# Where SBUF operands begin: H, the split weights and two operand pairs at multiples of 512 bytes

## The chip, the cores and the metric

One NeuronCore of a Trainium2 chip runs the whole program in one launch. The metric is the device time of one execution in microseconds (us), and lower is better. Beside it stands the profile of one execution: its span runs from the first to the last instruction of the core.

## The reference

A hybrid layer and a two-layer decoder over 256 tokens of width 1024, all in float32. Cut to what matters here, nearly all of its arithmetic is dense products of a 256-row activation with large weight matrices:

```python
# first block
h = rms_norm(x, norm_g) * (1.0 + scale) + shift
... = split(h @ w_in)                      # 1024 x 3724: four attention branches
term = sigmoid(h @ w_merge[i]) * (yi @ w_br[i])
x = x + gate * (merged @ w_out)
# second block, for each of two layers
x = x + conv_or_diff_attention(rms_norm(x))            # w_pw1, w_pw2 / w_q, w_k, w_v, w_o
x = x + memory_cross_attention(rms_norm(x), mem)       # w_q, w_k, w_v, w_o
x = x + (silu(h @ w_gate) * (h @ w_up)) @ w_down       # 1024 x 2816, twice, and 2816 x 1024
```

## The kernel before

The five engines have one instruction stream each, written out by hand in a fixed order, with semaphores between them. A plan lists all weights in the order of use, in chunks of at most four 128-row tiles by 512 columns (8 KB in each partition). SyncE loads a chunk into one of four buffers `w_raw`. Nothing but the buffers' release holds the loads back.

A float32 product is made of three products in the float32r type: each operand is split into a high part (its rounding to float32r) and a low part (the rest). For weights, ScalarE writes `w_high` (`act_split`, L553) and VectorE writes `w_low = w_raw - w_high` (`vec_split`, L563), in three buffers each. An activation is split once into an operand pair, and there are five kinds of these:

- `H`, one pair of [128, 8, 256], reused for every normalised input of a projection
- `hidden`, the feed-forward's inner activation (22 tiles of 256 tokens)
- `o_mem`, the output of the memory attention, ahead of its output projection
- `mem`, the memory tokens, for keys and values of both layers
- `y_op`, the gated outputs of the four branches

TensorE computes with a stationary operand (LDWEIGHTS, 128 columns; "PEld" in the profile) and a moving operand that streams through (MATMUL). Two functions write the split products.

`pe_block` (its matmul is L629) goes through a chunk and issues low x high, high x low and high x high for each tile. With tokens as the product's rows, the stationary operand is a 128-token slice of the activation and the moving one is 512 columns of `w_high` or `w_low`. With features as rows it is the other way round: 128 columns of the weights are stationary, and the 256 tokens of the activation move. In a row of the profile the moving operand is named first, so `product<-w_high,H` has weights moving, and `product<-H,w_high` has H moving.

`pe_apart` is used for the feed-forward's gate and up products. It issues a pair: `w_high` stationary under the high and low parts of H in one matmul of 2 x 256 columns (L666; the two runs of 256 lie 8,192 bytes apart), and `w_low` stationary under the high part, 256 columns (L668).

Other products stay in plain float32. The program's list has one matmul for each of these, and the trace has two passes for it: the convolution's second projection (L2443), the depthwise convolution as diagonals (L2467), attention scores and the like. Transposes (L691, L776 and others) are single passes of 128 columns.

All buffers lie in one arena of SBUF. `sb` places a tensor at the next free byte of each partition, rounded to 32 bytes; `layout`, `layout_branches` and `layout_second` call it in turn, so what a tensor begins at follows from the sizes ahead of it. The arena's first byte is 16,512. Where the operands of the split products begin, as remainders:

| tensor | begins at byte | mod 512 | mod 64 |
|---|---|---|---|
| H (high, and low 8,192 further) | 46,112 | 32 | 32 |
| w_raw, w_high, w_low (10 buffers, 8,192 each) | 62,496 to 136,224 | 32 | 32 |
| hidden high, low | 147,360 and 169,888 | 416 | 32 |
| o_mem high, low | 184,224 and 192,416 | 416 | 32 |
| y_op (four) | 204,032 and on | 256 | 0 |
| mem high, low | 212,288 and 220,480 | 320 | 0 |
| X, HN | 18,624 and 26,816 | 192 | 0 |

A slice of 128 or 512 float32 columns is 512 or 2,048 bytes long, so slices of these tensors keep the remainder, but for the chunks of `w_in` that are 396 columns wide.

Of the kernel before, what the change touches and what calls it, by code (L numbers as in the profile page):

```python
# [14 lines left out]
P = 128  # L15
D = 1024
S = 256
NT = S // P
# [11 lines left out]
FF = 2816  # L30
FT = FF // P
CK, CN = 4, 512
RMS_EPS, LN_EPS = 1e-6, 1e-5
NEG = -1e30
TINY = 1e-30
# [7 lines left out]
N_VECTOR_ROWS = sum(n for *_, n in VECTORS.values())  # L43
# [8 lines left out]
COMMON = {"ident": (0, 128), "ones": (128, 128), "causal": (256, 256), "invfreq": (512, 8), "half": (520, 8)}  # L52
COMMON_W = 528
# [224 lines left out]
class Kernel:  # L278
# [21 lines left out]
    def sb(self, name, shape, dt=F32, at=None):  # L300
# [3 lines left out]
            assert self.at <= self.limit, (name, self.at)  # L304
        return self.nc.alloc_sbuf_tensor_at(name, list(shape), dt, offset=at)

    def pair(self, name, tiles, n=S, at=None):
        step = 4 * tiles * n
        return tuple(self.sb(f"{name}_{part}", [P, tiles, n], F32R, None if at is None else at + i * step)[:, :, :]
                     for i, part in enumerate(("high", "low")))  # L310
# [43 lines left out]
    def layout(self):  # L354
        w = self.w
        self.limit = self.top - 4 * FIRST_W
        self.common = self.sb("common", [P, COMMON_W])
        self.ident, self.ones, self.causal, self.invfreq, self.half = (
            self.common[:, at:at + n] for at, n in (COMMON[name] for name in ("ident", "ones", "causal", "invfreq", "half")))
        self.X, self.HN = self.sb("X", [P, NT, D]), self.sb("HN", [P, NT, D])  # L360
        self.gains_at = self.at
        self.gains = [self.sb(f"gain{i}", [P, D]) for i in range(2)]
        self.stats, self.stat_at, self.st = self.sb("stats", [P, 728]), 0, {}
        self.whole_conv = self.sb("whole_conv", [P, KT, S], at=self.at + 4 * KT * S)
        parts = self.sb("H", [P, 2, KT, S], F32R)
        h = parts[:, 0, :, :], parts[:, 1, :, :], parts[:, :, :, :]
        names = ["first", "merged", "conv", "ln", "mem0", "ffn0", "kv", "q", "att", "mem1", "ffn1"]
        ops = {name: Operand(name, h, before) for before, name in zip([None, *names], names)}
        self.H_first, self.H_merged, self.H_conv, self.H_ln, self.H_kv, self.H_q, self.H_att = (
            ops[name] for name in ("first", "merged", "conv", "ln", "kv", "q", "att"))  # L370
        self.H_mem, self.H_ffn = ([ops[f"{name}{layer}"] for layer in range(2)] for name in ("mem", "ffn"))
        self.w_raw = [self.sb(f"w_raw{i}", [P, CK * CN]) for i in range(self.N_RAW)]
        self.w_first = [self.sb(f"w_first{i}", [P, CK * CN], at=self.at + 4 * CK * CN * i) for i in range(self.N_SPLIT)]
        self.w_high = [self.sb(f"w_high{i}", [P, CK * CN], F32R) for i in range(self.N_SPLIT)]
        self.w_low = [self.sb(f"w_low{i}", [P, CK * CN], F32R) for i in range(self.N_SPLIT)]
        self.vector_rows, self.vector_cols = self.sb("vector_rows", [N_VECTOR_ROWS, P]), self.sb("vector_cols", [P, N_VECTOR_ROWS])
        at, self.vcol = 0, {}
        for name, (*_, n) in VECTORS.items():
            self.vcol[name] = self.vector_cols[:, at:at + n]
            at += n  # L380
        self.two_roots, self.neg_lam, self.c_silu = self.stat("two roots", 2 * NT), self.stat("neg lambda", 1), self.stat("c silu", KT)
        for name in ("cos", "sin", "cos angle", "sin angle"):
            self.stat(name, NT * ROT // 2)

        def bank(name):
            return self.ctx.enter_context(self.nc.psum_tensor(name, [P, 512], F32))
        self.product = Ring("product", [bank(f"product{i}") for i in range(4)])
        self.small = Ring("small", [bank(f"small{i}") for i in range(4)])
        common_end = self.at
        self.layout_condition()  # L390
        self.at = self.after_gate
        self.layout_branches()
        self.limit = self.top - 8 * KT * S
        self.mem_op = Operand("mem", self.pair("mem", KT, at=self.limit))
        self.at = common_end
        self.layout_second()
        self.norms = {
            ("mem", 0): Norm(self, "mem0", self.H_mem[0]), ("ffn", 0): Norm(self, "ffn0", self.H_ffn[0]), ("after", 0): Norm(self, "kv", self.H_kv),
            ("q", 1): Norm(self, "q", self.H_q, "kv"), ("mem", 1): Norm(self, "mem1", self.H_mem[1]), ("ffn", 1): Norm(self, "ffn1", self.H_ffn[1]),
            ("after", 1): Norm(self, "final"),  # L400
        }
# [35 lines left out]
    def layout_second(self):  # L437
        self.junk = self.sb("junk", [P, CN])
        after_junk = self.at
        self.rotated = self.ring("rotated", 2, [P, 4 * DH * ROT // 2])  # L440
        self.mem_keys, self.mem_values = self.sb("mem_keys", [P, KT, S]), self.sb("mem_values", [P, NT, D])
        after_kv = self.at
        self.conv_in, self.conv_out = self.sb("conv_in", [P, KT, TAPS - 1 + S]), self.sb("conv_out", [P, KT, S])
        self.taps, self.tap_rows = self.sb("taps", [P, KT, TAPS]), self.sb("tap_rows", [TAPS, D])
        self.glu, self.diagonals = self.ring("glu", 2, [P, 2, S]), self.ring("diagonal", 4, [P, 4, P])
        self.mean_of, self.diag_root = self.sb("mean_of", [P, P]), self.sb("diag_root", [P, NT, P])
        self.variance = self.sb("ln_variance", [P, S])
        self.at = after_kv
        self.vals, self.attended = self.sb("vals", [P, NT, D]), self.sb("attended", [P, NT, D])
        self.q_t, self.k_t = self.sb("q_t", [P, DH, S]), self.sb("k_t", [P, DH, S])  # L450
        self.diff_rings = self.ring("drows", 4, [P, 512]), self.ring("dturned", 2, [P, 512])
        self.at = after_kv
        self.memory_rings = self.ring("mrows", 3, [P, 512]), self.ring("mturned", 2, [P, 512])
        self.q_mem = self.sb("q_mem", [P, KT, S])
        o = self.pair("o_mem", KT)
        self.o_mem = [Operand(f"o_mem{layer}", o) for layer in range(2)]
        self.at = after_junk
        hidden = self.pair("hidden", FT)
        self.hidden = [Operand(f"hidden{layer}", hidden) for layer in range(2)]
        self.mids = self.ring("mid", 2, [P, CK, S])  # L460
        self.up_sums = [self.sb(f"up_sums{b}", [P, 2, S]) for b in range(2)]
        self.ffn_diagonal, self.ffn_roots = self.sb("ffn_diagonal", [P, NT, P]), self.sb("ffn_roots", [P, S])
        self.positions, self.lambda_rows = self.sb("positions", [P, NT], I32), self.sb("lambda_rows", [P, 4, HD])
# [2752 lines left out]
```

## Time and profile before

| | |
|---|---|
| time, median of 3 runs | 1140.58 us (1140.39 to 1140.60) |
| span of the profiled execution | 1136.0 us |
| median less the span | 4.6 us |
| TensorE busy | 1106.3 us, 97% of the span |
| VectorE, ScalarE, GpSimd busy | 67%, 48%, 4% |
| granted TensorE clock, mean over the span | 0.998 |
| share of TensorE in the chain of work that ended last | 91% |
| mean DMA rate | 172 GB/s |

The profiled execution's own time is not recorded apart from its span; the 4.6 us between the span and the median are taken as what lies around it. Matmuls are pipelined in the profile: a row gives each one's time from its start to the end of its own pipeline, which overlaps the next. How fast TensorE really goes is seen in how far apart the matmuls start, so a stretch of one kind, divided by the number that start in it, is the figure to read. Where a window is asked for, its count also takes in matmuls that are still draining at its left edge: one where the columns are 512 wide, two where they are 256 wide.

### The profile page before, as it was taken

What the parts mean: (1) busy time and instruction counts of PE and PEld (TensorE: products, weight loads), DVE (VectorE), ACT (ScalarE), POOL (GpSimd) and SP (SyncE); (2) the same over time, 40 slices, a digit from 0 to 9 for tenths busy, and PEclk for the clock granted to TensorE, in tenths of its full rate; (3) what the DMA queues carried; (4) which work ended last, traced back from release to release, by engine and by line L of the source; (5) the groups of instructions that cost most, each with busy time, mean ns of one, the idle gap of its engine ahead of it and who ended that gap; (6) DMA issues with size and microseconds to landing.
All of it is one profiled execution on the core that took longest, in us unless ns stands there. A gap on an engine that the chain in (4) does not pass through costs nothing.

```text
span 1136.0 us, 15034 instructions
## 1 busy us (share of the span) xinstructions
PE 1106.3 (97%) x6141; PEld 951.5 (84%) x6141; DVE 759.4 (67%) x1049; ACT 549.2 (48%) x782; POOL 49.2 (4%) x82
## 2 busy tenths in 40 slices
PE   3999999999999999999999999999999999999997
PEld 3689978787898887988988988788988989888886
DVE  4637676865679997545688845556967545778642
ACT  2347654344350446655444544556765545444442
POOL 3021000000010000001000000000011000000000
PEclk9999999999999999999999999999999999999999
DMA  9965354755665405534655555544445335555450
GB/s 322 352 192 167 129 189 146 269 177 168 220 172 156 141 4 183 185 112 146 178 176 175 192 196 190 178 170 149 148 149 183 127 116 186 186 185 186 162 171 38
DMA packets 118358, 195.08 MB, mean 172 GB/s; under 512 B 6297, under 2 KB 39217, under 8 KB 118288
## 3 DMA queue, kind: packets, MB, share of 16 engines
q1 hardware_dynamic: 115728, 187.51, 49.7%
q0 software_dynamic: 2560, 6.60, 2.1%
q8 instruction: 48, 0.79, 0.3%
q14 instruction: 22, 0.18, 0.0%
HBM read 193.04 MB, written 1.05 MB: 171 GB/s over the span
## 4 chain that ended last, share of the span: by engine, by line
PE 91%; DVE 4%; ACT 2%; DMA 1%; issue 1%; POOL 1%; SPq 0%; ACTq 0%; DVEq 0%; POOLq 0%
PE product L629 56%; PE product L666 5%; PE small L666 5%; PE product L2443 5%; PE product L668 3%; PE small L668 3%; PE small L2467 2%; PE product L931 2%; ACT w_high L553 1%; PE small L776 1%; PE small L2008 1%; DMA w_raw<-in_w_ada 1%; PE small L691 1%; PE small L1378 1%; PE small L2029 1%
## 5 line engine op out<-in xcount | busy, mean ns | idle before, releaser
L563 DVE TENSOR_TENSOR w_low<-w_raw,w_high 128x2048 fp32r<-128x2048 f32 (+3 forms) x160 | 349.9, 2190 | 181.8 <-ACT w_high L553 180.2
L553 ACT ACTIVATE w_high<-w_raw 128x2048 fp32r<-128x2048 f32 (+3 forms) x160 | 292.9, 1832 | 187.2 <-PE product L629 151.0
L629 PE MATMUL product<-w_high,H 128*128 128x512 f32 (+2 forms) x736 | 239.5, 393 | 0.0
L629 PEld LDWEIGHTS product<-w_high,H 128*128 128x128 f32 x736 | 137.9, 188 | 28.5 <-issue 2.2
L629 PE MATMUL product<-H,w_high 128*128 128x256 f32 x816 | 154.0, 286 | 0.2 <-ACT queries_keys L1025 0.2
L629 PE MATMUL product<-w_low,H 128*128 128x512 f32 (+2 forms) x368 | 142.4, 387 | 0.0
L629 PEld LDWEIGHTS product<-H,w_high 128*128 128x128 f32 x816 | 128.9, 191 | 2.2 <-issue 1.3
L629 PE MATMUL product<-H,w_low 128*128 128x256 f32 x408 | 115.7, 284 | 0.0
L666 PE MATMUL product<-H,w_high 128*128 128x512 f32 x256 | 90.8, 399 | 0.0
L666 PE MATMUL small<-H,w_high 128*128 128x512 f32 x256 | 90.8, 399 | 0.0
L629 PEld LDWEIGHTS product<-w_low,H 128*128 128x128 f32 x368 | 69.3, 188 | 11.8 <-issue 0.2
L629 PEld LDWEIGHTS product<-H,w_low 128*128 128x128 f32 x408 | 78.0, 191 | 0.3
L2611 DVE SCALAR_TENSOR_TENSOR conv_out<-conv_in,taps,conv_out 128x256 f32<-128x256 f32 x179 | 73.9, 479 | 0.9
L668 PE MATMUL product<-H,w_low 128*128 128x256 f32 x256 | 71.9, 281 | 0.0
L668 PE MATMUL small<-H,w_low 128*128 128x256 f32 x256 | 71.9, 281 | 0.0
L629 PE MATMUL product<-w_high,hidden_low 128*128 128x512 f32 x176 | 69.5, 395 | 0.0
L629 PE MATMUL product<-w_low,hidden_high 128*128 128x512 f32 x176 | 69.4, 395 | 0.0
L629 PE MATMUL product<-w_high,hidden_high 128*128 128x512 f32 x176 | 69.4, 395 | 0.0
L666 PEld LDWEIGHTS small<-H,w_high 128*128 128x128 f32 x256 | 48.1, 188 | 12.1
L666 PEld LDWEIGHTS product<-H,w_high 128*128 128x128 f32 x256 | 48.1, 188 | 12.0
L2443 PE MATMUL product<-whole_conv,w_raw 128*128 128x256 f32 x256 | 55.5, 379 | 0.0
L2443 PEld LDWEIGHTS product<-whole_conv,w_raw 128*128 128x128 f32 x256 | 48.6, 190 | 6.6
(394 smaller groups left out, 1736.4 us busy)
## 6 DMA issues: line engine op xcount, KB each, us to landing
w_raw<-in_ffn_w_gate SPq DMA_DIRECT2D x20, 1024.0 KB, 5.1
w_raw<-in_ffn_w_up SPq DMA_DIRECT2D x20, 1024.0 KB, 5.1
w_raw<-in_ffn_w_down SPq DMA_DIRECT2D x20, 1024.0 KB, 5.0
w_raw<-in_w_merge SPq DMA_DIRECT2D x16, 1024.0 KB, 5.1
w_raw<-in_w_ada SPq DMA_DIRECT2D x16, 512.0 KB, 9.8
w_raw<-in_mem_w_k SPq DMA_DIRECT2D x8, 1024.0 KB, 5.0
w_raw<-in_mem_w_v SPq DMA_DIRECT2D x8, 1024.0 KB, 5.1
w_raw<-in_conv_w_pw SPq DMA_DIRECT2D x16, 512.0 KB, 5.2
```

What stands on the lines that cost most here:

```text
L553: k.act.eng.activation(chunk_view(k, k.w_high[j], i), raw_of(k, i), ACT.Copy).then_inc(*k.act.tells("weights_high", ("weights high", i)))
L563: k.vec.eng.tensor_tensor(low, raw, high.bitcast(F32), ALU.subtract).then_inc(*k.vec.tells("weights_low", ("weights low", i)))
L629: mm = pe.eng.matmul(bank[:, off:off + wide], a, r, start=b not in started, stop=True, skip_group_check=True)
L666: pe.eng.matmul(bank[:, :].rearrange("p (i n) -> p i n", n=S), high[:, j, column], x.parts[:, :, first + j, :], start=first + j == 0, stop ...
L668: mm = pe.eng.matmul(bank[:, 0:S], low[:, j, column], x.high[:, first + j, :], start=False, stop=True, skip_group_check=True)
L691: tr = k.pe.eng.transpose(bank[:, i * P:(i + 1) * P], src[:, c:c + P], k.ident)
L776: tr = k.pe.eng.transpose(bank[:, j * S + t * P:j * S + (t + 1) * P], k.X[:, t, c:c + P], k.ident)
L931: mm = pe.eng.matmul(bank[:, off:off + wide], a, r, start=(name, b) not in begun, stop=True, skip_group_check=True)
L1378: mm = pe.eng.matmul(scores[:, i * nk:(i + 1) * nk], q[:, h, t * P:(t + 1) * P], kk_of(h)[:, 0:nk], start=i == 0, stop=True, skip_group_ch ...
L2443: mm = pe.eng.matmul(bank[:, half * S:(half + 1) * S], raw[:, kt, half * P:(half + 1) * P], k.whole_conv[:, kt, :], start=kt + half == 0, ...
L2467: mm = pe.eng.matmul(bank[:, 0:S], slot[:, i, :], k.conv_in[:, f, tap:tap + S], start=tap in (0, VEC_TAPS) and i == 0, stop=tap == TAPS - 1)
L2611: V.eng.scalar_tensor_tensor(y[:, f, :], src, wt, y[:, f, :], ALU.mult, ALU.add).then_inc(*V.tells("taps_vec", ("conv out", f)))
```

## The change

No instruction is added, taken away or moved: all 8,254 instructions of the five engines stand in the same order with the same shapes, operands and semaphores. What changes is the byte at which tensors begin. A new method `to_line` advances the allocator to the next multiple of 512. `layout` puts the small `vector_cols` first, goes to a line, and then places H and the weight buffers, all of which are multiples of 512 long. X, HN, the gains, the constants and the statistics follow. In `layout_second`, `o_mem` and `hidden` begin at a line too. `mem` and `y_op` stay where they are.

```diff
+LINE = 512
...
+    def to_line(self, past=0):
+
+        self.at += (past - self.at) % LINE
+
...
     def layout(self):
         w = self.w
         self.limit = self.top - 4 * FIRST_W
-        self.common = self.sb("common", [P, COMMON_W])
-        self.ident, self.ones, self.causal, self.invfreq, self.half = (
-            self.common[:, at:at + n] for at, n in (COMMON[name] for name in ("ident", "ones", "causal", "invfreq", "half")))
-        self.X, self.HN = self.sb("X", [P, NT, D]), self.sb("HN", [P, NT, D])
-        self.gains_at = self.at
-        self.gains = [self.sb(f"gain{i}", [P, D]) for i in range(2)]
-        self.stats, self.stat_at, self.st = self.sb("stats", [P, 728]), 0, {}
+        self.vector_cols = self.sb("vector_cols", [P, N_VECTOR_ROWS])
+        self.to_line()
         self.whole_conv = self.sb("whole_conv", [P, KT, S], at=self.at + 4 * KT * S)
         parts = self.sb("H", [P, 2, KT, S], F32R)
...
         self.w_low = [self.sb(f"w_low{i}", [P, CK * CN], F32R) for i in range(self.N_SPLIT)]
-        self.vector_rows, self.vector_cols = self.sb("vector_rows", [N_VECTOR_ROWS, P]), self.sb("vector_cols", [P, N_VECTOR_ROWS])
+        self.X, self.HN = self.sb("X", [P, NT, D]), self.sb("HN", [P, NT, D])
+        self.gains_at = self.at
+        self.gains = [self.sb(f"gain{i}", [P, D]) for i in range(2)]
+        self.common = self.sb("common", [P, COMMON_W])
...
+        self.stats, self.stat_at, self.st = self.sb("stats", [P, 728]), 0, {}
+        self.vector_rows = self.sb("vector_rows", [N_VECTOR_ROWS, P])
...
         self.q_mem = self.sb("q_mem", [P, KT, S])
+        self.to_line()
         o = self.pair("o_mem", KT)
...
         self.at = after_junk
+        self.to_line()
         hidden = self.pair("hidden", FT)
```

After it, H (16,896), the weight buffers (33,280 to 107,008), hidden (147,456 and 169,984) and o_mem (184,320 and 192,512) all begin at 0 mod 512; y_op and mem stay at 256 and 320, X and HN go from 192 to 0, and the statistics from 192 to 64.

## Rows read from the trace of the kernel before

**Rows 1.** The page: busy time (share of the span) of each engine, clock by slices.

```profile
PE 1106.3 (97%) x6141; PEld 951.5 (84%) x6141; DVE 759.4 (67%) x1049; ACT 549.2 (48%) x782; POOL 49.2 (4%) x82
...
PEclk9999999999999999999999999999999999999999
...
PE 91%; DVE 4%; ACT 2%; DMA 1%; issue 1%; POOL 1%; SPq 0%; ACTq 0%; DVEq 0%; POOLq 0%
```

**Rows 2.** TensorE in windows: length, busy (count), clock, DMA share, GB/s.

```profile
237.54:248.20 10.66, 10.66 (x48) 1.00 0.51 176
276.55:281.91 5.36, 5.36 (x24) 1.00 0.48 185
415.23:420.35 5.12, 5.12 (x23) 1.00 0.00 0
515.41:524.96 9.55, 9.55 (x42) 1.00 0.40 135
1067.94:1129.03 61.09, 61.09 (x265) 1.00 0.31 104
954.57:965.84 11.27, 11.27 (x96) 1.00 0.52 183
553.88:644.20 90.32, 90.32 (x513) 1.00 0.57 187
```

**Rows 3.** Timeline of TensorE: mem moving, first and last (start us, us).

```profile
287.65 0.28 PE L629 MATMUL product<-mem_high,w_low 128*128 128x256 f32 x1
...
290.10 0.28 PE L629 MATMUL product<-mem_high,w_low 128*128 128x256 f32 x1
```

**Rows 4.** Chain of work that ended last: plain float32 passes, transposes (start us, us).

```profile
332.08 55.45 PE product L2443 x256
...
284.36 0.44 PE small L691 x4
```

**Rows 5.** TensorE's groups by line and form: count, busy us, mean ns.

```profile
L629 PE MATMUL product<-w_high,H 128*128 128x512 f32 x672 | 220.5, 397 | 0.0
L629 PE MATMUL product<-H,w_high 128*128 128x256 f32 x816 | 154.0, 286 | 0.2 <-ACT queries_keys L1025 0.2
L629 PE MATMUL product<-w_low,H 128*128 128x512 f32 x336 | 131.6, 392 | 0.0
L629 PE MATMUL product<-H,w_low 128*128 128x256 f32 x408 | 115.7, 284 | 0.0
L666 PE MATMUL product<-H,w_high 128*128 128x512 f32 x256 | 90.8, 399 | 0.0
L668 PE MATMUL product<-H,w_low 128*128 128x256 f32 x256 | 71.9, 281 | 0.0
L629 PE MATMUL product<-w_high,hidden_low 128*128 128x512 f32 x176 | 69.5, 395 | 0.0
L629 PE MATMUL product<-w_high,mem_low 128*128 128x512 f32 x64 | 26.2, 410 | 0.0
L629 PE MATMUL product<-w_high,o_mem_high 128*128 128x512 f32 x64 | 26.0, 406 | 0.0
L629 PE MATMUL product<-w_high,y_op_low 128*128 128x512 f32 x32 | 13.6, 423 | 0.0
```

**Rows 6.** Costliest groups and waits of VectorE and ScalarE (waiter <- releaser, us, times, longest).

```profile
L563 DVE TENSOR_TENSOR w_low<-w_raw,w_high 128x2048 fp32r<-128x2048 f32 (+3 forms) x160 | 349.9, 2190 | 181.8 <-ACT w_high L553 180.2
L553 ACT ACTIVATE w_high<-w_raw 128x2048 fp32r<-128x2048 f32 (+3 forms) x160 | 292.9, 1832 | 187.2 <-PE product L629 151.0
...
PE small L880 <- DVE gain L579: 8.6, 1, 8.6
```

**Rows 7.** All engines, feed-forward's gate and up: length, busy of PE, PEld, DVE, ACT, POOL.

```profile
554.31:643.99 89.68, 89.68 (x510) 77.71 (x509) 71.65 (x91) 42.78 (x37) 0.00 (x0) 1.00 0.57 188
```

**Rows 8.** DMA: GB/s by slices, time to landing, and the chain's longest piece.

```profile
GB/s 322 352 192 167 129 189 146 269 177 168 220 172 156 141 4 183 185 112 146 178 176 175 192 196 190 178 170 149 148 149 183 127 116 186 186 185 186 162 171 38
...
w_raw<-in_ffn_w_gate SPq DMA_DIRECT2D x20, 1024.0 KB, 5.1
...
3.64 10.17 DMA w_raw<-in_w_ada
```

More of the change, by code:

```diff
@@ L375, in layout @@
         self.w_low = [self.sb(f"w_low{i}", [P, CK * CN], F32R) for i in range(self.N_SPLIT)]
-        self.vector_rows, self.vector_cols = self.sb("vector_rows", [N_VECTOR_ROWS, P]), self.sb("vector_cols", [P, N_VECTOR_ROWS])
+        self.X, self.HN = self.sb("X", [P, NT, D]), self.sb("HN", [P, NT, D])
+        self.gains_at = self.at
+        self.gains = [self.sb(f"gain{i}", [P, D]) for i in range(2)]
+        self.common = self.sb("common", [P, COMMON_W])
+        self.ident, self.ones, self.causal, self.invfreq, self.half = (
+            self.common[:, at:at + n] for at, n in (COMMON[name] for name in ("ident", "ones", "causal", "invfreq", "half")))
+        self.stats, self.stat_at, self.st = self.sb("stats", [P, 728]), 0, {}
+        self.vector_rows = self.sb("vector_rows", [N_VECTOR_ROWS, P])
         at, self.vcol = 0, {}
```

## The prediction

> **What bounds the kernel now.** I read the page first. TensorE is busy for 97% of the span, its clock is granted in full in every slice (the 2.4 GHz level), and it holds 91% of the chain that ended last [rows 1]. No other engine comes near. So the time is the sum of what TensorE takes per matmul, and a change that touches no instruction can only matter if it alters that figure, or a transfer that TensorE waits for.
>
> The second view is TensorE in short windows of one kind of matmul each, with the busy time divided by the matmuls that start in the window [rows 2]. The reader is to compare these periods with what the columns would take at one cycle of the 2.4 GHz clock each, which all of them are a little above: 213.3 ns for 512 columns and 106.7 ns for 256. In the order of the rows:
>
> - weights moving, H stationary: 10.66 us for 47, 226.8 ns
> - weights moving, y_op stationary: 5.36 us for 23, 233.0 ns
> - weights moving, mem stationary: 5.12 us for 22, 232.7 ns
> - weights moving, o_mem stationary: 9.55 us for 41, 232.9 ns
> - weights moving, hidden stationary: 61.09 us for 263, 232.3 ns (the two that drain at the left edge are 256 wide)
> - H moving, 256 columns: 11.27 us for 94, 119.9 ns
> - the feed-forward's pair, three runs of 256 columns in two matmuls: 90.32 us for 511 matmuls, 353.5 ns a pair
>
> The timeline adds mem moving, 256 columns: 21 starts in 2.45 us, 116.7 ns [rows 3].
>
> Three things stand out. Every one of these is 10 to 34 ns over its columns, though the engine never idles. Second, the same moving tile goes by at 226.8 or at 233 ns according to which tensor is stationary, and the row for mem has no DMA traffic at all (share 0.00), so it isn't traffic: what differs between H, y_op, mem, o_mem and hidden is where they begin. Third, the plain float32 passes show no such loss: 55.45 us for 256 is 216.6 ns for 256 columns, 3.3 ns above two cycles a column (213.3 ns), and a transpose takes 110 ns [rows 4].
>
> **The change, part by part.** Removed and added instructions: none. All that can change is a cost per matmul, so I look for a rule in the periods.
>
> All excesses are near multiples of 6.67 ns, the time of 16 columns, or 64 bytes of float32. H stationary: 13.5 ns, two steps. y_op, mem, o_mem, hidden stationary: 19.0 to 19.7 ns, three. H moving: 13.2 ns, two. The pair: 353.5 - 320.0 = 33.5 ns, five, for two matmuls and three runs. Mem moving: 10.0 ns, one and a half. My reading: one step belongs to each run of the moving operand that begins 32 bytes into a block of 64, because such a run touches 17 blocks instead of 16 (33 instead of 32). A second belongs to each matmul. A third, or part of one, comes where the stationary tile begins at another remainder of 512 than the moving one. This gives the pair 3 + 2 = 5 steps, as found. Mem is the one moving operand that begins at a multiple of 64, and it alone is below two steps. The plain passes, at two cycles a column, would have room for a part-filled block.
>
> The Trainium skill, "SBUF — State Buffer", section "Specifications (TRN2)", gives 16-byte lines within which accesses run at full rate; by that rule alone a start at 32 is as good as one at 0, and the sum would be zero; no run here settles it, since no float32r product has both tiles at a multiple of 64. Its page "TensorE: Matmul & The Clock Gate", section "Part 2: What happens when you issue a matmul", says that loading the next weights takes no read bandwidth from the running matmul. The trace disagrees with this one: 226.8 against 233 ns with the same moving tile.
>
> Price of the first step, for a run that begins 32 past a multiple of 64 and will begin at one. The trace has no float32r run with both operands so placed, so I bound it. From below: H moving less mem moving, 119.9 - 116.7 = 3.2 ns, or 8 cycles of 2.4 GHz (3.3 ns). From above: every excess goes, down to the levels of rows 4. I take 6.67 ns, one step, because mem moving carries an unlike stationary tile, which costs 5 to 6 ns where weights move, and so hides part of its advantage.
>
> Counts [rows 5]; where a tensor has three groups of equal count, one is shown.
>
> - weights moving: H stationary 672 + 336, hidden 3 x 176, mem and o_mem 3 x 64 each, y_op 3 x 32. Together 2,016 runs x 6.67 ns = 13.4 us
> - H moving, 256 columns: 816 + 408, and L668 2 x 256 (the row shown has a twin in the other set of banks). 1,736 runs = 11.6 us
> - H moving, L666: 2 x 256 matmuls of two runs. 1,024 runs = 6.8 us
> - narrower chunks of w_in, 96 matmuls: 0.6 us
> - mem moving, 384 matmuls: its start doesn't change, nothing
>
> That is 32.4 us. Then the third step: hidden and o_mem come to the weights' remainder. 528 x (232.3 - 226.8) = 2.9 us and 192 x (232.9 - 226.8) = 1.2 us, together 4.1 us. For mem and y_op the difference of remainders goes from 288 to 320 and from 224 to 256; all unlike starts measured (224, 288 and 384 apart) lie within 0.7 ns of each other, so nothing. Sum 36.5 us.
>
> What lies beside it. ScalarE's and VectorE's splits now read and write tiles at line starts; I cost that at nothing, because ScalarE waits for TensorE in the split (151.0 us in all) and VectorE for ScalarE [rows 6]. Without that cover, 1% on the 349.9 us of `w_low` would be 3.5 us. When TensorE gets faster, what is late next? In the gate and up products a chunk takes 16 pairs, 5.66 us now and 5.33 us then; VectorE is busy for 71.65 of 89.68 us there, 80%, and would come to 85% [rows 7]. The loads move 1 MB per chunk in 5.1 us each, with four buffers, at 185 to 190 GB/s; the first slices show 322 and 352 GB/s, so there is room [rows 8]. The splits and loads stay hidden.
>
> DMA: the destinations of all weights move by 32 bytes modulo 64. Only the start waits for DMA, 10.17 us of the chain [rows 8], after which TensorE waits 8.6 us for VectorE's sums [rows 6]. Between 322 and 352 GB/s lie 9%, so as an estimate from these rows under 1 us either way; I take zero. The moved X, HN and statistics began at multiples of 64 already.
>
> I take off half a microsecond for places where a branch's softmax, not TensorE, sets the pace: 36 us. The span goes from 1136.0 to 1100.0 us. With the 4.6 us outside it the time is 1104.6 us, 3.2% below the median. A measurement of this kernel tells 0.2%, 2.3 us, from no change.
>
> **The rivals.**
>
> Likeliest, chance 0.62: as above. Its own range: with 3.3 ns for each of 4,872 runs, 16.1 + 4.1 = 20 us, 1120 us; if the second step goes as well and everything comes down to rows 4, about 10 ns on the 1,008, 1,224 and 96, 27 on the 512 pairs, 16 on the 1,008 with other stationary tiles and 7 on mem moving, 56 us, 1085 us.
>
> Only the difference counts, chance 0.13. If a matmul sees only how far its two tiles lie apart modulo 512, H and the weights, both at 32 before and both at 0 after, gain nothing, and hidden and o_mem gain their 4.1 us: 1136.5 us. For it: the one contrast with the same moving tile (226.8 against 233) is of this kind. Against it: mem moving has unlike remainders and is yet faster than H moving.
>
> Nothing changes, chance 0.15: 1140.6 us. The excess would be a fixed price of the float32r type, and the contrast between stationary tensors would come from their place further up. For it: 13.2 to 13.5 ns are found at 256 and at 512 columns alike, as a fixed price would be. The 16-byte lines of the Trainium skill's page "SBUF — State Buffer" (section "Specifications (TRN2)") end here too. Against it: the 3.3 ns of mem moving.
>
> Slower, chance 0.10: a stationary tile that begins on a multiple of 64 costs a step by itself. The two that do so now, y_op and mem, are among the dearest rows (233.0 and 232.7), and the only cheap one begins at 32. If H and the weights as stationary tiles lose 6.1 ns in the 1,008 and 1,736 matmuls and the 512 pairs' wide ones, and the moving operand gains nothing, that is 3,256 x 6.1 = 20 us, and the time is 1160 us. It decides as soon as weights moving under H come out above 227 ns. Against it: hidden and o_mem begin 32 past a multiple of 64, as H does, and are as dear as mem.
>
> **How the numbers follow.** Faster by over 0.2%: the likeliest and the second case, 0.75. Within 0.2%: 0.15. Slower: 0.10. The range reaches from 1090 to 1141 us: up to "nothing changes", since without it a quarter would be left out, and down to 1090, a little short of the 1085 that needs every second step to vanish; the slower case stays outside. The likeliest case's own range is 1085 to 1120 us.
>
> **What would show it.** In the same windows of the changed kernel: weights moving under H and under hidden 220 ns, under o_mem 220, under mem and y_op 226 to 227; H moving 113.3 ns; the pair 333 ns; mem moving 116.7, the plain passes 216.6 and transposes 110, all three unchanged. H moving at 116.7 would mean the lower price. Only hidden and o_mem at 227, with all else as before, would be the second case. TensorE's idle time should stay near 30 us; if it grows by more than 5 us in the feed-forward, the splits or the loads have become late and the sum is too large. The prediction is wrong if the periods under H stay at 226.8 ns, or if they fall and the span doesn't follow.

## The result and the profile after

The changed kernel takes 1132.95 us (median of 4 executions, 1132.86 to 1133.05) against 1140.49 us, a ratio of 0.994 with a 95% interval of 0.9926 to 0.9954. The direction was right; the size was not: 7.5 us came off where 36 us were forecast. The profiled span went from 1136.0 to 1131.6 us.

The page of the changed kernel: busy time of each engine, granted clock and GB/s by slices, the chain's shares.

```profile
PE 1102.6 (97%) x6141; PEld 951.2 (84%) x6141; DVE 759.4 (67%) x1049; ACT 549.0 (49%) x782; POOL 49.2 (4%) x82
...
PEclk9999999999999999999999999999999999999999
...
GB/s 348 335 187 169 128 189 147 272 175 169 221 173 153 144 7 180 186 112 136 178 178 184 187 204 185 182 173 150 149 150 172 129 114 201 187 186 186 145 189 38
...
PE 92%; DVE 4%; ACT 2%; DMA 1%; issue 1%; SPq 0%; POOL 0%; ACTq 0%; DVEq 0%; POOLq 0%
```

Against [rows 1] nothing has changed in kind: the same instructions in the same counts, TensorE still the bound, 3.7 us less busy. TensorE in windows (length, busy and count, granted clock, DMA share, GB/s); the first four rows are for later, the last six are the stretches of [rows 2], in the order H, y_op, mem, o_mem stationary, H moving, hidden stationary:

```profile
20.00:30.00 10.00, 9.87 (x34) 1.00 1.08 393
30.00:40.00 10.00, 10.00 (x42) 1.00 1.07 395
198.00:201.50 3.50, 3.50 (x21) 1.00 1.05 393
201.50:208.60 7.10, 6.08 (x30) 1.00 0.29 83
236.54:247.20 10.66, 10.66 (x48) 1.00 0.52 179
275.48:280.69 5.21, 5.21 (x24) 1.00 0.48 182
414.09:419.23 5.14, 5.14 (x24) 1.00 0.00 0
514.26:523.58 9.32, 9.32 (x42) 1.00 0.40 131
951.68:962.95 11.27, 11.27 (x96) 1.00 0.51 181
1065.04:1124.69 59.65, 59.65 (x266) 1.00 0.31 106
```

The windows run from one matmul's start to another's, so the divisors are the same 47, 23, 22, 41, 94 and 263 as in the prediction. That gives 226.8 ns for H stationary, as before to the nanosecond; 226.5 for y_op (was 233.0); 233.6 for mem (was 232.7); 227.3 for o_mem (was 232.9); 119.9 for H moving, as before; 226.8 for hidden (was 232.3). The pair has not moved either: TensorE's groups of the feed-forward, by form (count, busy us, mean ns), were 90.8 and 71.9 us in [rows 5].

```profile
L675 PE MATMUL product<-H,w_high 128*128 128x512 f32 x256 | 90.8, 399 | 0.0
...
L677 PE MATMUL product<-H,w_low 128*128 128x256 f32 x256 | 71.9, 281 | 0.0
```

Everything that was to go from 226.8 to 220 and from 119.9 to 113 stood still. Of the four tensors whose place relative to the weights changed, hidden, o_mem and y_op came down to H's level; mem, which went from 288 to 320 bytes off modulo 512, did not. Matched instruction by instruction, the two traces differ by 0.8 us at the first stage's end, 0.35 through the branches and y_op, 0.33 and 0.28 in the two stages of o_mem, and 1.46 and 1.47 in the two down projections, with 0.3 us given back between; together the 4.4 us of the spans. The other 3.1 us of the 7.5 are in no place of these two traces. Each execution's time is 1.3 us above its own span, in this kernel here and in both kernels in the later comparisons. So the 4.6 us which the prediction put around the span of before were 1.3 us, and a profiled execution that was about 3 us shorter than the timed ones.

Three questions followed: distance or absolute begin; what the start is worth; where the 3 us are.

### The profile page after: what moved, and what is told of

The parts are those of the page before. It is cut to its first block, busy times and chain, and to the rows that moved or that the text cites. A ratio compares the mean times of both kernels' runs of the same rounds, so it can differ in the third digit from the quotient of the medians.

```text
span 1131.6 us, 15034 instructions
## 1 busy us (share of the span) xinstructions
PE 1102.6 (97%) x6141; PEld 951.2 (84%) x6141; DVE 759.4 (67%) x1049; ACT 549.0 (49%) x782; POOL 49.2 (4%) x82
## 4 chain that ended last, share of the span: by engine, by line
PE 92%; DVE 4%; ACT 2%; DMA 1%; issue 1%; SPq 0%; POOL 0%; ACTq 0%; DVEq 0%; POOLq 0%
PE product L638 57%; PE product L675 5%; PE small L675 5%; PE product L2452 5%; PE product L677 3%; PE small L677 3%; PE small L2476 2%; PE product L940 2%; PE small L785 1%; PE small L2017 1%; PE small L700 1%; DMA w_raw<-in_w_ada 1%; ACT w_high L562 1%; PE small L1387 1%; PE small L2038 1%; DVE w_low L572 1%
## 5 line engine op out<-in xcount | busy, mean ns | idle before, releaser
L675 PE MATMUL product<-H,w_high 128*128 128x512 f32 x256 | 90.8, 399 | 0.0
L675 PE MATMUL small<-H,w_high 128*128 128x512 f32 x256 | 90.8, 399 | 0.0
L677 PE MATMUL product<-H,w_low 128*128 128x256 f32 x256 | 71.9, 281 | 0.0
L677 PE MATMUL small<-H,w_low 128*128 128x256 f32 x256 | 71.9, 281 | 0.0
```

The lines of the kernel that those rows point to most:

```text
L675: pe.eng.matmul(bank[:, :].rearrange("p (i n) -> p i n", n=S), high[:, j, column], x.parts[:, :, first + j, :], start=first + j == 0, stop ...
L677: mm = pe.eng.matmul(bank[:, 0:S], low[:, j, column], x.high[:, first + j, :], start=False, stop=True, skip_group_check=True)
```

## The experiments

### Only hidden and o_mem

The kernel before, with nothing but these two moved to the weights' remainder of 32.

```diff
+        self.to_line(32)
         o = self.pair("o_mem", KT)
...
+        self.to_line(32)
         hidden = self.pair("hidden", FT)
```

> The layout of the kernel before, with hidden and o_mem alone moved from 416 to 32 mod 512, where H and the weights begin. Theory D (a float32r matmul's period depends on how far its stationary tile begins from its moving one, modulo 256): weights moving over hidden and o_mem go from 232.3 and 232.9 to 226.7 ns, everything else stays, the span falls by 3.0 us for hidden and about 0.4 for o_mem, to about 1132.6 us; H and the weights being at 32 or at 0 plays no part. Rival A (a start at 0 mod 64 or 512 is what counts): no change, 1136.0 us, since nothing begins at a line. The time outside the span (4.5 us before, 1.3 us in the changed kernel): if it goes with the places of the tensors that were moved ahead of or behind the weights, it stays at 4.5 us here and the time is about 1137.1 us; if it goes with the operand pairs, the time is about 1133.9 us.

1134.2 us, ratio 0.9962 (0.9949 to 0.9976), span 1132.9 us. TensorE in windows, for y_op, o_mem and hidden:

```profile
276.84:282.21 5.37, 5.37 (x25) 1.00 0.47 180
515.63:524.96 9.33, 9.33 (x42) 1.00 0.40 128
1066.28:1125.92 59.64, 59.64 (x266) 1.00 0.31 106
```

o_mem is at 227.6 ns and hidden at 226.8, while y_op, which wasn't moved, stays at 233.5. Two lines of the diff give 3.1 us of span, though this execution's first load ended the chain's wait 0.5 us later than in the kernel before. The gain of the two down projections and of o_mem comes with their place relative to the weights, and neither of the two begins at a multiple of 64 here.

### All operands at 32

The changed kernel with 32 in all three places, so that H, the weights, hidden and o_mem begin where the forecast saw the trouble, but together.

```diff
-        self.to_line()
+        self.to_line(32)
```

> The changed kernel with every line start moved 32 bytes on: H, the weights, hidden and o_mem at 32 mod 512, X and HN too, y_op at 288. Theory D: all periods as in the changed kernel (226.7 under H, hidden, o_mem and y_op, 119.9 with H moving), span 1131.6 to 1132.4 us. Rival A: back to the periods of a misaligned start, which by the result are the same under H, so A expects hidden and o_mem at 232 and a span of about 1135 us. For the first transfers, 0.8 us earlier in the changed kernel: if the destinations' start at a multiple of 64 brings that, it is gone here and the span is 1132.4 us. For the 3.2 us outside the span: if it comes from the new order of the tensors, the time stays at 1133 us; if from their starts at 512, it is about 1136 us.

1133.71 us, ratio 0.9965 (0.9952 to 0.9978), span 1132.1 us. TensorE in windows: two of the start, then H stationary, y_op, H moving, hidden.

```profile
20.00:30.00 10.00, 9.09 (x32) 1.00 1.09 357
30.00:40.00 10.00, 10.00 (x41) 1.00 1.08 363
237.06:247.72 10.66, 10.66 (x48) 1.00 0.53 170
276.00:281.21 5.21, 5.21 (x24) 1.00 0.47 182
952.09:963.36 11.27, 11.27 (x97) 1.00 0.53 181
1065.45:1125.09 59.64, 59.64 (x265) 1.00 0.32 106
```

226.8, 226.5, 119.9 and 226.8 ns: every period is that of the changed kernel. A begin at 32 costs a matmul nothing, so the forecast's first step does not exist. y_op tells one thing more. It lay at 256 and the weights at 0 in the changed kernel, at 288 and 32 here: a distance of 256 is as good as none. Only the first two rows differ from the changed kernel: 357 and 363 GB/s where it had 393 and 395.

### Three distances at once, twice

The three buffers of the split weights at different remainders, which gives other distances to every operand inside one run. The diff is that of the first kernel.

```diff
+        self.w_first, self.w_high, self.w_low = [], [], []
+        for i, past in enumerate((0, 32, 64)):
+            self.to_line(past)
+            self.w_first.append(self.sb(f"w_first{i}", [P, CK * CN], at=self.at))
+            self.w_high.append(self.sb(f"w_high{i}", [P, CK * CN], F32R))
+            self.w_low.append(self.sb(f"w_low{i}", [P, CK * CN], F32R))
+        self.to_line(64)
```

> The changed kernel with the three sets of weight buffers (high and low) at 0, 32 and 64 mod 512, H, hidden and o_mem at 0, y_op and mem at 320. Theory D: with weights moving, matmuls from set 0 take 226.7 ns under H, hidden, o_mem, and those of sets 1 and 2 about 233 ns; under y_op and mem, 320 away, set 2 (64) takes 226.7 ns (256 apart) and sets 0 and 1 take 233; with H moving, 256 columns, set 0 takes 119.9 ns and sets 1 and 2 less, 116.7 to 118. Rival (each tensor has a price of its own, by where it lies): the three sets behave alike under H. Time: some 4 us above the changed kernel under D, unless the feed-forward's pair gains by unlike starts.

> As the run with weights at 0, 32 and 64, with the three sets at 96, 128 and 192 mod 512; H, hidden and o_mem at 0, y_op at 192, mem at 320. Theory D with a period of 256: no set is like H, so weights moving over H, hidden and o_mem take about 233 ns in all sets, y_op 226.7 with the set at 192, mem 233 in all; H moving takes 116.7 to 118 ns in all. If the period were 128, the set at 128 would take 226.7 over H. Time: some 7 us above the changed kernel, or below it if the feed-forward's pair gains more by unlike starts than the others lose.

The second kernel has 96, 128 and 192 in place of 0, 32 and 64, and a statistics tile of 664 columns in place of 728, which brings y_op to 192. 1135.99 and 1137.36 us, one execution each. With each matmul's two addresses from the program beside its start in the trace, the mean period of consecutive starts falls into classes by the begin of the stationary tensor less that of the moving one, modulo 256. For weights moving, 512 columns, by one frequent operand of each class (class 0 from hidden in the changed kernel, since short runs that change buffers read up to 4 ns higher there; the groups of one class lie within 1.5 ns otherwise):

```
distance  0      32     64     96     128    160    192    224
ns        226.8  233.2  233.1  233.1  232.7  233.4  229.2  233.2
```

Two classes are cheap, 0 and, less so, 192; the sign counts, since 64 is as dear as the rest. For 256 columns moving it is another list. There the first period behind matmuls of another kind has to be left out, since it is 190 ns or more at every distance, as in the kernel before behind four transposes (TensorE's timeline; the start after 290.57 comes 0.21 us later, the next one 0.11):

```profile
290.22 0.60 PE L691 MATMUL small<-common,merged 128*128 128x128 f32 x4
290.57 0.37 PE L629 MATMUL product<-mem_high,w_high 128*128 128x256 f32 x1
290.78 0.28 PE L629 MATMUL product<-mem_low,w_high 128*128 128x256 f32 x1
290.89 0.28 PE L629 MATMUL product<-mem_high,w_low 128*128 128x256 f32 x1
```

The other periods of H moving have a mean of 119.8 ns at 0, 118.3 at 32 and 96, 115.5 at 64, 119.4 at 128 and 117.1 at 192. Distance 0, where H stands before and after, is the dearest. That also explains mem moving, which has distances of 224 and 192: over all 354 of these periods it takes 116.9 ns before and 117.4 after, against H's 119.8. The distance is not all, since at 64 periods of 113 to 114 and of 117 to 118 ns are both frequent; what decides between them is open. The pair, over the stretch of [rows 2], came out at 353.4 and 350.6 ns in these two kernels, and by the three sets of buffers between 347.0 and 353.7, but they also moved `w_low` nearer to `w_high`, and I can't tell the two apart.

### The changed kernel again

> The changed kernel once more, unaltered, beside the kernel before on the same chip. If the part of the difference that the two traces do not show place by place (about 3 of 7.5 us) comes from stretches at the lower granted clock that fall differently from execution to execution, then the difference of medians here lies anywhere between 4 and 8 us, the spans of the kernel before spread over 1 us or more, and the longer a span the lower its mean granted clock; the shortest spans of the two kernels differ by 4 to 5 us. If the layout itself gives those 3 us, the difference is 7.5 us again, and the shortest spans differ by that too.

1133.81 us (1132.6 to 1136.57) against 1138.19 us (1136.64 to 1140.84) for the kernel before beside it: a ratio of 0.9962 (0.9948 to 0.9976) and a difference of 4.4 us, not 7.5. The profiled execution has a span of 1134.1 us, 2.5 more than the first profile of the same kernel. TensorE in windows shows why:

```profile
198.00:201.50 3.50, 3.50 (x13) 0.50 0.94 353
201.50:208.60 7.10, 7.10 (x21) 0.55 0.00 0
208.60:215.00 6.40, 6.40 (x30) 1.00 0.76 245
```

Here the granted clock is at its lower level (1.2 GHz) from 197.7 us on for 10.2 us. The first profile of the kernel has 1.00 in these stretches (198.00 and 201.50, above), starts 51 matmuls in them instead of 34, and has 1.02 us idle to spare. By the matched starts, 3.5 us are lost there; 0.8 us were won before it, at the start, and 0.2 us behind it. Up to it the engine was busy in both, at the full clock.

### w_raw alone

The kernel before, `w_raw` at a multiple of 512, the split weights again at 32; to make room the statistics tile has 664 columns in place of 728, of which no more are used.

```diff
+        self.to_line()
         self.w_raw = [self.sb(f"w_raw{i}", [P, CK * CN]) for i in range(self.N_RAW)]
+        self.to_line(32)
```

> The kernel before with one tile moved: w_raw begins at a multiple of 512, w_first again 32 bytes past one; H stands 256 bytes from where it stood relative to the split weights. Theory 'distance modulo 256, and the start apart': every matmul period as in the kernel before (over H 226.7 ns, hidden 232.4, o_mem 232.9, y_op 233, mem 233), and 0.5 to 1.0 us off the start alone, the piece of the chain on the first load of w_ada down from about 10.2 to about 9.2 us: span about 1135.2 us. Rival 'absolute begins': H at another begin changes the 226.7 ns. Rival 'the start does not hang on w_raw but on X or the constants': the piece stays at 10.2 us.

> The same kernel as the run on w_raw alone, one more profile of it, to see whether two profiled executions of one layout differ in stretches at the lower granted clock. If the clock dips are by chance, this profile shows a mean granted clock or a span unlike the other's, with the difference inside one or a few stretches of some 3 us at half the clock; if the layout fixes them, both profiles agree to 0.3 us at every place.

1137.36 us, ratio 0.9996 (0.9986 to 1.0005): nothing that can be told from zero. The periods are those of before, H's 226.7 ns too, now across a distance of 256. The rate at the start is that of the changed kernel (TensorE in windows):

```profile
20.00:30.00 10.00, 8.80 (x35) 1.00 1.08 392
30.00:40.00 10.00, 10.00 (x42) 1.00 1.07 395
```

So the destination of `w_raw` sets the rate: 356 to 363 GB/s in these two windows in the four kernels with it at 32, 391 to 396 in all the others, wherever `w_first` lies. But the time doesn't follow: the chain's piece on the first load of `w_ada` was 10.52 us in this profile and 9.34 us in the second profile of the same kernel, as wide a scatter as the 10.17 [rows 8] and 9.20 us of before and after. The second profile has the lower clock for 3.4 us, the first for 10.2 us, both from 198 us on. The dips are a matter of the execution, not of the layout alone.

### Everything at 64

The changed kernel with the split weights, hidden, o_mem and y_op at 64, which puts mem (still at 320) at distance 0 and the weights at 64 from H; `w_raw` stays at 0. The statistics tile is shortened to 664 columns again, which brings y_op to 64.

```diff
+        self.to_line(64)
         self.w_first = [self.sb(f"w_first{i}", [P, CK * CN], at=self.at + 4 * CK * CN * i) for i in range(self.N_SPLIT)]
...
-        self.to_line()
+        self.to_line(64)
```

> The changed kernel with w_first, w_high, w_low, hidden, o_mem and y_op's parts 64 bytes past a multiple of 512, mem's 64 past a multiple of 256, and H and w_raw at a multiple of 512. Theory 'distance modulo 256': hidden, o_mem, y_op and also mem (distance 0, was 64) at 226.7 to 228 ns; the weights moving over H, now at distance 64 of 256, slower than 226.7 (from 229 to 233 by the two earlier layouts); H moving 117 to 118 ns in place of 120 (3 to 4 us less), the pair 356.3 in place of 353.6 (1.4 us more), H's own matmuls 2 to 3 us more: span 1129 to 1131.5 us against 1131.6. Rival 'a begin 64 past a multiple of 512 costs by itself': hidden and o_mem back at 232 ns, span about 1135 us.

1129.67 us (1128.33 to 1130.05), ratio 0.9922 (0.991 to 0.9934), span 1128.7 us, the fastest so far. TensorE in windows, in the order H, y_op, mem, o_mem stationary, H moving, hidden:

```profile
236.09:246.86 10.77, 10.77 (x49) 1.00 0.51 176
275.32:280.54 5.22, 5.22 (x24) 1.00 0.49 190
423.35:428.36 5.01, 5.01 (x23) 1.00 0.61 209
513.23:522.55 9.32, 9.32 (x43) 1.00 0.39 124
949.09:960.16 11.07, 11.07 (x96) 1.00 0.55 186
1062.04:1121.70 59.66, 59.66 (x265) 1.00 0.31 106
```

mem is at 227.7 ns where before and after have 232.7 and 233.6; hidden and o_mem stay low, so 64 is no bad begin in itself. H stationary pays 2.3 ns (229.1) and H moving wins 2.1 in this stretch (117.8), 3.9 over all its periods without those behind another kind (115.9 against 119.8). By the means: 1,224 x 3.9 = 4.8 us and 192 x 5.3 = 1.0 us won, 1,008 x 1.5 = 1.5 us and, mem moving now at 119.7 in place of 117.4, 384 x 2.3 = 0.9 us lost; 3.4 us, where the spans differ by 2.9. The pair stayed at 353.6 ns, so my 356.3 was wrong.

### TensorE kept busy at the start

24 matmuls of the constants while TensorE waits for the first load, in the kernel before, the changed one, and the one with everything at 64. They add work only.

```diff
+    for _ in range(24):
+        pe.eng.matmul(k.product.tensors[3][:, 0:P], k.ident, k.ident, start=True, stop=True, skip_group_check=True)
     pe_first_columns(k, 0)
```

> The kernel before with 24 matmuls of the constants (128 x 128, results overwritten later) on TensorE between about 8 and 16 us, where it waits for the first load; this adds work, the output stays. In the six profiles so far in which the granted clock rose at 24.3 us or later there was no stretch at 0.50 near 198 us, in the four where it rose from 23.6 to 24.2 us there was one of 3.4 or 10.2 us. Theory 'when the clock rises decides': it now rises at one place before 16 us in every execution, the first stage to 26 us is 2 to 4 us shorter, and the executions agree more closely with each other than the kernel before's do (5 us from 1136.6 to 1140.8), whether with a stretch at 0.50 in all of them or in none; span 1132 to 1136 us. Rival 'the dip is by chance': runs spread over 3 us or more as before.

> The changed kernel with the same 24 matmuls. Theory 'the layout is worth what the matmul periods give, 4.0 to 4.5 us, and the rest of the first 7.5 us is the clock': the median is 4.0 to 5.0 us under that of the kernel before with the same matmuls, both measured here. Rival 'the layout itself gives 7.5 us': 7 us or more under it.

> The layout of all parts at 64 with the same 24 matmuls: if what was gained is additive, 3 to 3.5 us under the changed kernel with these matmuls, and the fastest of all kernels run here: 1125 to 1128 us.

1137.23 us (1136.5 to 1138.42), 1131.24 us (1130.33 to 1135.54) and 1127.95 us (1127.77 to 1128.08); ratios to the kernel before 0.9997 (0.9988 to 1.0005), 0.9952 (0.9937 to 0.9967) and 0.9914 (0.9902 to 0.9927). The granted clock rises at 13.4 to 15.0 us in place of 23.6 to 26.5. My rule that an early rise brings the dip fell: the first of the three still has one, the third none, and the second has an early one, at 20.3 us. The executions of the first and the third do agree more closely (within 1.9 and 0.3 us, where the kernel before beside them spreads over 4.4), those of the second don't (5.2). The first, in a window of TensorE:

```profile
199.30:202.70 3.40, 3.40 (x14) 0.50 0.94 348
```

The expected 2 to 4 us at the start did not last: by the matched starts the first is 3.7 us ahead of the kernel before at 27 us, and 0.45 us at 60. The third is 3.3 us under the second, as expected. The difference between the first two is 6.0 us, between what either theory expected, and 7.0 us between their profiled spans. One part is in the start, as TensorE's timeline of the first shows (start us, us; idle before and releaser in brackets):

```profile
34.78 1.05 PE L880 MATMUL small<-common,gain 128*128 128x1 f32 x8 [0.32 <-DVE gain L579]
...
43.91 1.05 PE L880 MATMUL small<-common,gain 128*128 128x1 f32 x8 [0.65 <-DVE gain L579]
```

The changed kernel with the same filling has no such waits. TensorE, quicker there, now runs up against the sums of the loads at 356 to 362 GB/s and not at 391 to 395: 1.1 us by the matched starts. Another part is the dip, 1.6 us in the first one's profile and none at that place in the second's. The rest is 0.8 us by which the second is ahead at 27 us, and 3.4 us from the periods.

## Why the prediction was wrong

The step that failed is the first: "one step belongs to each run of the moving operand that begins 32 bytes into a block of 64". Its price of 6.67 ns, with 3.2 ns as its lower bound, was a reading of periods in which no operand pair had been moved. Measured, it is zero in all three large terms (weights moving, H moving, the pair): nothing falls when the begin goes from 32 to 0, and the kernel with all at 32 has the periods of the one with all at 0. The 32.4 us of the sum go with it. The Trainium skill, "SBUF — State Buffer", section "Specifications (TRN2)", has lines of 16 bytes, by which 0 and 32 are equally good; these two runs agree with it, and the prediction took the other side.

The evidence for the step, beside the near multiples of 6.67 ns, was the 3.2 ns by which mem moving beat H moving. That was the distance. The prediction took an unlike stationary tile to cost mem moving 5 to 6 ns, as it does where weights move; with 256 columns moving it saved 0.4 to 4.3 ns at every distance measured. With everything at 64, mem still begins at 320, a multiple of 64, but at distance 0, and its 116.9 ns have become 119.7, H's level of before. H moving, at an unlike begin there, got faster by 3.9 ns.

The third step was right in kind and was what the second rival rested on: hidden was put at 2.9 us and measured 2.9; o_mem at 1.2 us, measured 0.6 in its two stages. That rival's 4.1 us, off the span of 1136.0, give 1131.9; the span measured 1131.6. Its "modulo 512" should have been 256: y_op, at a distance of 256, came down as well, which the prediction put among the unlike starts, for about 0.3 us.

That the prediction took the DMA's destinations at zero was wrong as to the rate, by 9 to 10%, and right, within what can be measured, as to time: 0.8 us by place in the first two traces, none in the kernel with `w_raw` alone. It stops being free when TensorE is quicker at the start. The Trainium skill, "DMA: Bandwidth & Descriptors", section "How a descriptor splits into AXI transactions", starts the first transaction of a row that doesn't begin at a multiple of 256 bytes at the boundary below; it tells this of what a transaction reads. By that page, as an estimate that takes the rule over to destinations, a row of 2 KB at 32 takes 9 transactions in place of 8. The sign and roughly the size fit `w_raw`; that `w_first` at 32 cost nothing beside it does not fit, and no run here says why.

The "4.6 us outside" the span are 1.3 us. In the executions with a mean granted clock of 0.998 or more, the spans of before in that comparison were 1135.3 to 1137.0 us (9 of 17, median 1136.1), those of the changed kernel 1131.3 and 1132.4 there and 1131.6 to 1131.8 in the first one; at 0.994 or 0.995 the spans of before were 1139.0 to 1139.5, which makes times of 1140.3 to 1140.8. So the layout is worth 4.2 to 4.5 us, and dips of up to 3.5 us lie on top. The first comparison's extra 3.1 us have about the size of one long dip in each execution of before (1140.28 to 1140.60 us) and none in the changed kernel's. That this is what happened is argued, not shown, since those executions of before have no clock on record. Whether a layout can make dips likelier is open.

No split and no load became late: TensorE's idle time stayed at 29 us, as said.

## What to carry to other kernels

When two rows of a profile differ and two things differ between them, move the one thing in one tensor and look, before counting instructions: the two-line kernel here would have settled the sum. Where split-float32 matmuls are the bound, choose the distance between the operands modulo 256, for each direction by its own table; with 512 columns of weights moving it is worth up to 2.7% of a matmul (226.7 against 233 ns). And compare a single profile with timed medians only after looking at each one's mean granted clock: 0.5% of the clock was 3 us here, most of what was to be measured.

## What the runs showed of the hardware

- A float32r matmul of 512 columns takes 226.7 ns when stationary and moving tensor begin 0 or 256 bytes apart, 229 at 192, and 232.3 to 233.6 at the other multiples of 32 modulo 256; at one distance, absolute begins of 0, 32 and 64 gave the same. With 256 columns of H moving the order is another: 119.8 at 0, 115.9 at 64.
- Loads into `w_raw` at a multiple of 512 ran at 391 to 396 GB/s, at 32 past one at 356 to 363, with the queues full.
- The granted clock fell to 0.50 near 198 us, in one and the same dense part of the program, in 5 of 13 profiles, for 3.4 or 10.2 us, at a cost of 1.6 or 3.5 us. Two executions of one kernel differ in it.
